# Prompt attention of a hybrid decoder step: values stationary, output in features, two stores moved over stage seams

**Profiler page.** One profiled execution on the slowest core, in us unless ns is written; L12 is line 12 of the kernel. 1 busy time (PEld: TensorE's weight loads), 2 busy tenths in 40 slices (PEclk: granted clock), 3 DMA queues, 4 the chain that ended last, 5 costly groups with the idle time before them and its releaser, 6 DMA issues. The chain is left out here.

```text
span 1679.0 us, 23114 instructions
## 1 busy us (share of the span) xinstructions
PE 1491.6 (89%) x8428; PEld 779.8 (46%) x8429; DVE 884.0 (53%) x2104; ACT 449.6 (27%) x917; POOL 229.6 (14%) x210
## 2 busy tenths in 40 slices
PE   4998999999999989998979989814999999999991
PEld 3764434555644457775546744412333333333330
DVE  2224469999999955444327716863233323333323
ACT  4113451321111144552335532210022222112221
POOL 0001001110000000001131610101122222222221
PEclk9999999999999999999989999956999999999995
DMA  9213112542434250007666266509999999999983
GB/s 353 71 51 90 52 51 76 175 142 78 138 134 143 83 206 1 1 1 324 248 230 246 66 198 195 191 17 335 386 377 381 381 380 379 385 387 379 380 304 88
DMA packets 136609, 340.08 MB, mean 203 GB/s; under 512 B 15777, under 2 KB 26297, under 8 KB 133882
## 3 DMA queue, kind: packets, MB, share of 16 engines
q1 hardware_dynamic: 114714, 234.74, 39.0%
q0 software_dynamic: 21792, 103.95, 17.6%
HBM read 288.35 MB, written 49.78 MB: 201 GB/s over the span
## 5 line engine op out<-in xcount | busy, mean ns | idle before, releaser
L2787 PE MATMUL banks<-arena 128*64 x1008 | 438.8, 595 | 5.0 <-issue 3.3
L2788 PE MATMUL banks<-arena 128*64 128x512 f32 x1008 | 438.9, 595 | 0.0
L1220 PE MATMUL banks<-arena 128*128 128x512 f32 (+2 forms) x896 | 346.5, 544 | 0.9 <-ACT arena L1349 0.9
L2787 PEld LDWEIGHTS banks<-arena 128*64 128x64 f32 x1008 | 136.7, 137 | 282.1 <-issue 282.1
L1506 DVE TENSOR_SCALAR_CACHE_REDUCE arena<-arena 128x384 uint8<-128x384 f32 (+3 forms) x224 | 246.0, 1142 | 3.4
L1220 PEld LDWEIGHTS banks<-arena 128*128 128x128 f32 x896 | 168.6, 191 | 167.6 <-issue 121.3
L2875 DVE TENSOR_TENSOR arena<-arena,banks 128x256 f32<-128x256 f32 x42 | 15.8, 417 | 262.9 <-PE banks L2788 262.9
L2788 PEld LDWEIGHTS banks<-arena 128*64 128x64 f32 x1008 | 136.7, 137 | 0.0
L2838 ACT ACT_TABLE_LOAD x20 | 25.7, 1283 | 281.1 <-PE banks L2788 243.7
L1781 DVE CUSTOM_DVE_ANT_0 arena<-banks,arena 128x512 f32<-128x512 f32 (+3 forms) x96 | 51.5, 575 | 78.8 <-PE banks L1716 78.7
L1739 PEld LDWEIGHTS banks<-arena 128*128 128x128 f32 x576 | 68.0, 192 | 23.5 <-ACT arena L1836 17.8
(11 more groups left out here) (442 smaller groups left out, 1969.8 us busy)
## 6 DMA issues: line engine op xcount, KB each, us to landing
arena<-in_w SPq DMA_DIRECT2D x63, 2048.0 KB, 23.1
arena<-in_ada_w SPq DMA_DIRECT2D x12, 2048.0 KB, 8.1
arena<-in_w_in SPq DMA_DIRECT2D x6, 2048.0 KB, 8.6
arena<-in_ada_final_w SPq DMA_DIRECT2D x4, 2048.0 KB, 8.1
arena<-in_x_prompt SPq DMA_DIRECT2D x4, 1024.0 KB, 8.6
arena<-in_x_prompt SPq DMA_DIRECT2D x8, 512.0 KB, 4.7
tmp_yslot<-arena POOLq DMA_DIRECT2D x8, 512.0 KB, 5.2
tmp_h<-arena POOLq DMA_DIRECT2D x8, 512.0 KB, 3.2
```

What stands on the lines that cost most here:

```text
L1220: ins = pe.matmul(ps[0:m, ring[n] % 2, 0:cols], lhs(a), rhs(a), start=(a == 0), stop=(a == KD - 1))
L2787: pe.matmul(ps[0:HP, bank, :], x[:, 0:HP], Wt[:, bass.ds(at, 1), off:off + width].rearrange("p o a -> p (o a)"), **kw)
L2788: return pe.matmul(ps[HP:P, bank, :], x[:, HP:P], Wt[:, u, off:off + width], **kw)
```

**Timings so far.**

| | us |
|---|---|
| median of 3 runs (1681.84 to 1688.9) | 1685.67 |
| the profiled execution | 1680.76 |
| its span in the profile | 1679.0 |
| TensorE busy in the span | 1491.6 (89%) |
| VectorE busy | 884.0 (53%) |
| ScalarE busy | 449.6 (27%) |
| GpSimd busy | 229.6 (14%) |

**Computes.**

```python
def _select_attend(q, qi, wi, ki_all, q_pos, gather_kv):     # keep the best min(256, L//4) keys per query
    ...
    _, sel = lax.top_k(score, topk)
    ...
    logits = jnp.einsum('bqhgd,bqkhd->bqhgk', qg, k_sel) * (HEAD_DIM ** -0.5)   # 8 query heads, 4 kv heads, 64 wide
    p = jax.nn.softmax(logits, axis=-1)
    o = jnp.einsum('bqhgk,bqkhd->bqhgd', p, v_sel)
    return o.reshape(B, Tq, ATT_WIDTH)
...
    a = _rmsnorm(attend(q, k, v, qi, wi, ki), attn_out_g)        # over the 512 attention features of a token
    r, s_T = _hgrn2(hq, hf, hi, hg, lb, hg_out_g, s0)
    mix = jnp.einsum('bte,ed->btd', jnp.concatenate([a, r], axis=-1), w_out)
    x = x + gt1 * mix
```

**Patch.** In prompt attention the values (128 keys x 64 features) become the stationary operand and the turned exponentials (128 queries) are streamed; two heads go to the two halves of the output's partitions, so the output has features on the partitions. The turned pieces are ordered with the two heads of a piece next to each other. The softmax sums lie along queries, so their reciprocals are now widened (VectorE), turned by four matmuls with the identity (`spread_out`), copied out by ScalarE (`spread`), and multiplied in by VectorE (`out`); the next tile's first turning waits for that copy. GpSimd squares the output, multiplies it by the norm's gains and folds the squares, and TensorE sums them over partitions at the end of the stage. ScalarE issues the exponentials one head at a time, one unit ahead. `hgrn` no longer turns, copies or squares the prompt's attention rows, and GpSimd no longer scales the projection's weights. The store of the prompt's keys moves from the end of the projection stage into prompt attention, and the last store of the sample attention's output moves into `hgrn`, behind the loads of its values.

```diff
             sp.dma_start(reset, t["k_reset"].broadcast_to([P, T])).then_inc(s["const"], 16)
             sp.dma_start(mask.rearrange("p a b -> p (a b)"), t["k_masks"].bitcast(I32)).then_inc(s["const"], 16)
             sp.dma_start(Q, t["hq"]).then_inc(s["zq"], 16)
-            sp.wait_ge(k.s_att, 16 * DB * HKV)
             sp.dma_start(V[:, 0:NT - 1, :], t["hv"][:, 0:NT - 1, :]).then_inc(s["zv"], 16)
             sp.dma_start(V[0:NS, NT - 1, :], t["hv"][0:NS, NT - 1, :]).then_inc(s["zv"], 16)
+            store_sample_out(sp, k, DB // 2 - 1)
             sp.dma_start(gn, t["hg_out_g"].broadcast_to([P, 512])).then_inc(s["gn"], 16)
             sp.dma_start(S0.rearrange("p s (h e) -> p s h e", e=DK), t["state_hgrn"].rearrange("o s h p e -> p (o s) h e")).then_inc(s["s0"], 16)
             sp.dma_start(G[:, 0:NT - 1, :], t["hg"][:, 0:NT - 1, :]).then_inc(s["zv"], 16)
                 po.wait_ge(s["g"], q + 1)
                 po.tensor_tensor(R[0:r, i, :], R[0:r, i, :], G[0:r, i, :], ALU.mult).then_inc(s["gd"], 1)
 
-            po.wait_ge(k.s_att, 16 * DB * HKV)
-            po.dma_start(A[0:NS, NT - 1, :], t["att"]).then_inc(s["ain"], 16)
             po.wait_ge(k.s_gates, 16)
             po.wait_ge(s["lbv"], 1)
             for h in range(GH):
                 po.tensor_scalar(K[:, h, :], F[:, h, :], noml[:, h:h + 1], oml[:, h:h + 1], ALU.mult, ALU.add).then_inc(s["k"], 1)
+            po.wait_ge(k.s_att, 16 * DB * HKV)
+            po.dma_start(A[0:NS, NT - 1, :], t["att"]).then_inc(s["ain"], 16)
             po.wait_ge(s["zv"], 64)
             expand(0)
             po.wait_ge(s["gn"], 16)
...
+            def turn_samples():
+
+                pe.wait_ge(s["attm"], NQ)
+                pe.wait_ge(s["trc"], NQ)
+                pe.wait_ge(s["ain"], 16)
                 for a in range(4):
-                    ins = pe.transpose(ps[:, turned_at(i), a * P:a * P + r], A[0:r, i, a * P:(a + 1) * P], k.ident[0:r, 0:r])
+                    ins = pe.transpose(ps[:, 0, a * P:a * P + NS], A[0:NS, NT - 1, a * P:(a + 1) * P], k.ident[0:NS, 0:NS])
                 ins.then_inc(s["pt"], 1)
 
...
-                        ins = pe.matmul(ps[0:r, 4 + c, :], turned_to(i)[:, a, 0:r], wa[:, a, c * 512:(c + 1) * 512], start=(a == 0), stop=(a == 3))
+                        ins = pe.matmul(ps[:, 4 + c, :], A[:, i, a * P:(a + 1) * P], wa[:, a, c * 512:(c + 1) * 512], start=(a == 0), stop=(a == 3))
                     ins.then_inc(s["pm"], 1)
 
-            turn_att(0)
+            pe.wait_ge(k.s_wo[2], 64)
             for i in range(NPRE):
-                if i + 1 < NPRE:
-                    turn_att(i + 1)
                 project_att(i)
             pe.wait_ge(s["kin"], GH)
             pe.wait_ge(s["q"], GH)
...
-            def attention_squares(i):
-                r = ROWS[i]
-                if i:
-                    act.wait_ge(s["ssa"], i)
-                if i == NT - 1:
-                    act.wait_ge(s["ain"], 16)
-                act.activation(sqa[0:r, :], A[0:r, i, :], ACT.Square, accum_out=ssa[0:r, i:i + 1]).then_inc(s["ssa"], 1)
...
-            def columns(i):
-                r = ROWS[i]
-                act.wait_ge(s["pt"], i + 1)
-                if i >= 2:
-                    act.wait_ge(s["pm"], 2 * (i - 1))
-                act.activation(turned_to(i)[:, :, 0:r], ps[:, turned_at(i), :].rearrange("p (a n) -> p a n", n=P)[:, :, 0:r], ACT.Copy).then_inc(s["at"], 1)
...
             sp.wait_ge(s["rkv"], 1)
-            store(sp, s["kout"], "k", KC, HKV * HD)
+            k.kout = s["kout"]
...
             mb = ar.view(O_ACCS, PAST + DS)
             rsel = ar.view(O_Z + 3 * 4096, DB, NS)
+            with nc.allow_non_contiguous_dma(reason="512 values"):
+                for x in range(2):
+                    for pp in range(2):
+                        sp.dma_start(gac[x * HD:(x + 1) * HD, 2 * pp:2 * pp + 2], t["attn_out_g"].rearrange("o (pp x g d) -> pp x d (o g)", pp=2, x=2, g=2)[pp, x]).then_inc(s["ga"], 16)
+            store_columns(sp, k, k.kout, "k", KC, HKV * HD)
             sp.dma_start(mb[NS:P, 0:PAST], mb[0:NS, 0:PAST]).then_inc(s["sel"], 16)
...
             for b in range(2):
                 gather_past(po, k, past_keys(ar, b), "cache_k", b, s["past"])
             gather_past(po, k, past_values(ar, 0), "cache_v", 0, s["past"])
+            for i in range(NT - 1):
+                at = tile(4 * i)
+                sq = z[:, at, QC:QC + 512]
+                po.wait_ge(s["o"], i + 1)
+                po.tensor_tensor(sq, A[:, at, :], A[:, at, :], ALU.mult).then_inc(s["po"], 1)
+                if i == 0:
+                    po.wait_ge(s["ga"], 64)
+                po.wait_ge(s["po"], 3 * i + 1)
+                row = A[:, at, :].rearrange("p (a n) -> p a n", n=P)
+                po.tensor_tensor(row, row, gac.unsqueeze(2).broadcast_to([P, GH, P]), ALU.mult).then_inc(s["po"], 1)
+                po.tensor_tensor(sq[:, 0:256], sq[:, 0:256], sq[:, 256:512], ALU.add).then_inc(s["po"], 1)
+                po.wait_ge(s["po"], 3 * i + 3)
+                po.tensor_tensor(sq[:, 0:P], sq[:, 0:P], sq[:, P:2 * P], ALU.add).then_inc(s["sq"], 1)
             po.wait_ge(s["past"], 48)
 
         @block.tensor
...
             def turn(n, q):
 
-                x, c = divmod(q - 2 * first[n], pieces(n))
+                c, x = divmod(q - 2 * first[n], 2)
                 pe.wait_ge(s["e"], 2 * n + x + 1)
                 if q >= 2:
                     pe.wait_ge(s[("pca", "pcd")[q % 2]], q // 2)
+                if n and n % 4 == 0 and q == 2 * first[n]:
+                    pe.wait_ge(s["rbc"], n // 4)
                 for v in range(width(n, c) // P):
                     at = c * 512 + v * P
                     ins = pe.transpose(ps[:, 4 + q % 2, v * P:(v + 1) * P], L[n % 3][:, x, at:at + P], k.ident)
                 ins.then_inc(s["pt"], 1)
 
-            def weigh(n, q):
-                x, c = divmod(q - 2 * first[n], pieces(n))
-                i, h = n // 4, head(n, x)
-                if q == 2 * first[4 * i]:
+            def weigh(n, c):
+
+                m, i, pp = first[n] + c, n // 4, n % 4 // 2
+                if c == 0 and n % 4 == 0:
                     pe.wait_ge(s["ev"], i + 1)
                     if i >= 2:
                         pe.wait_ge(s["o"], i - 1)
-                pe.wait_ge(s[("pca", "pcd")[q % 2]], q // 2 + 1)
+                pe.wait_ge(s["pca"], m + 1)
+                pe.wait_ge(s["pcd"], m + 1)
                 for v in range(width(n, c) // P):
                     u = 4 * c + v
-                    ins = pe.matmul(ps[:, 6 + i % 2, h * HD:(h + 1) * HD], PT[q % 4][:, v, :], z[:, u, VC + (h // 2) * HD:VC + (h // 2 + 1) * HD],
-                                    start=(u == 0), stop=(u == tile(n)))
-                ins.then_inc(s["pv"], 1)
+                    for x in range(2):
+                        kv = VC + (2 * pp + x) * HD
+                        ins = pe.matmul(ps[x * HD:(x + 1) * HD, 6 + i % 2, n % 4 * P:(n % 4 + 1) * P], z[:, u, kv:kv + HD], PT[(2 * m + x) % 4][:, v, :],
+                                        start=(u == 0), stop=(u == tile(n)))
+                ins.then_inc(s["pv"], 2)
+
+            def spread_out(i):
+
+                pe.wait_ge(s["w"], 2 * i + 2)
+                pe.wait_ge(s["pca"], first[4 * i + 4])
+                for a in range(4):
+                    ins = pe.matmul(ps[:, 4, a * P:(a + 1) * P], wide[:, a * P:(a + 1) * P], k.ident, start=True, stop=True)
+                ins.then_inc(s["rb"], 1)
 
             queries(0)
...
                     for d in ahead:
                         logits(n + 2, d)
                     if q:
-                        weigh(owner[q - 2], q - 2)
-                        weigh(owner[q - 1], q - 1)
-            weigh(NU - 1, q)
-            weigh(NU - 1, q + 1)
+                        weigh(*piece[q // 2 - 1])
+                if n % 4 == 3:
+                    spread_out(n // 4)
+            weigh(*piece[-1])
+            pe.wait_ge(s["l"], 2 * first[NU])
+            pe.wait_ge(s["one"], 1)
+            for i in range(NT - 1):
+                pe.wait_ge(s["sq"], i + 1)
+                at = tile(4 * i)
+                ins = pe.matmul(ps[:, 0, at:at + 1], z[:, at, QC:QC + P], ones, start=True, stop=True)
+            ins.then_inc(s["sso"], 1)
 
         @block.vector
...
             def turned(n, q):
-                w = width(n, (q - 2 * first[n]) % pieces(n))
+                w = width(n, (q - 2 * first[n]) // 2)
                 ve.wait_ge(s["pt"], q + 1)
                 if q >= 4:
                     ve.wait_ge(s["pv"], q - 3)
                 ve.tensor_copy(PT[q % 4].rearrange("p a b -> p (a b)")[:, 0:w], ps[:, 5, 0:w]).then_inc(s["pcd"], 1)
 
+            def weights(i):
+
+                ve.wait_ge(s["e"], H * i + H)
+                ve.reciprocal(rden[:, H * i:H * i + H], den[:, H * i:H * i + H]).then_inc(s["rd"], 1)
+                ve.wait_ge(s["rd"], i + 1)
+                if i:
```

(154 more changed lines are left out.)

9 lines of the change are left out of this document (removed).

**After the run.** The kernel now needs 0.63% less time.

| | before | after |
|---|---|---|
| median, us | 1682.95 (6 runs, 1679.23 to 1688.9) | 1672.51 (6 runs, 1670.27 to 1677.79) |
| ratio to before | 1 | 0.9937, 95% interval 0.9914 to 0.9961 |
| span of the profiled execution, us | 1679.0 | 1669.2 |

The change is 10.4 us faster by the medians (1682.95 - 1672.51), 0.63% by the ratio, with an interval from 0.39 to 0.86%. First the groups of instructions by line and form of the kernel after, 590 to 765 us, the answer to the earlier trace rows.

A forecast was written before the change was run, and what follows sets the result against it. The prediction took TensorE as the bound where the change acts; its terms, -35 + 14 + 8 - 6 - 3 = -22 us, led from 1685.7 to 1664 us, 8 times in 10 between 1645 and 1684 us.

The forecast's parts named there:

- TensorE bounds prompt attention: Where the change acts, VectorE and ScalarE wait for TensorE (46.8 and 37.7 us), whose products with the values take 73.9 us.
- Two halves of the array side by side: Prompt attention's products with the values: 135 ns per pair of records, so 73.9 us fall to about 39, 35 us less.
- The rival: The two halves' weight loads do not overlap, each record still takes about 126 ns: about 1697 us; slower overall given 0.07.
- Spreading the reciprocals: On TensorE's path, eight times: four two-pass matmuls, 1 us, then a wait for ScalarE's copy, 0.8 us; 14 us together.
- The stage's end: End of prompt attention: the last tile's way through GpSimd and the sum over partitions add about 4 us.
- Exponentials one unit ahead: ScalarE's exponentials in prompt attention, issued only one unit ahead, cost perhaps 4 us in the short tiles.
- The seams: At stage ends, 4.83 us of SyncE issuing sample attention's last store and about 1 us at the keys' store go: -6.
- The store of the keys: At the seam of the keys' store, about 1 us leaves the path.
- The recurrence, 3 us less: Turnings and copies gone from the recurrence give perhaps 3 us.

**Why the change gained 0.63%, and what the prediction of 1664 us had right and wrong.**

**The main cause.** The kernel went from 1682.95 to 1672.51 us, ratio 0.9937 (0.9914 to 0.9961). Most of that is the two stores that were moved over stage ends: with these alone put back the kernel took 1679.51 us, 7.0 us more, and its ratio of 0.9985 (0.9967 to 1.0002) is not told from the kernel before. The rework of prompt attention, the bulk of the change, made the stage 7.6 us shorter (165.4 to 157.8 us): its products with the values went from 73.9 to 42.3 us, but turning the softmax's reciprocals to the new layout took most of that back. With that division left out the stage took 136.0 us, 21.8 us less. And what was left of the gain was lost behind the stage: in the profile of the kernel with both stores put back, prompt attention took 5.8 us less than before the change (159.6 us), the sample attention 1.7 us more (114.0 after 112.3) and the recurrence 1.7 us more (132.7 after 131.0).

**TensorE bounds prompt attention: right.** ScalarE's copies of the turned pieces waited 38.5 us for TensorE before and 35.6 us after. With the products alone put back to streamed values the stage grew by 20.6 us and TensorE's idle time hardly moved (17.3 to 16.4 us), so most of the saving in the products (20.6 of 31.7 us by the rows) reaches the stage. The order of ScalarE's exponentials does not decide it: with them two units ahead again the stage took 158.6 us.

**Two halves of the array side by side, 35 us less: right in kind, too large.** The rows lost 31.6 us. The prediction took 135 ns for a pair of records from another stage's sets of four; after the change a group of 16 records, eight pairs, fills 1.02 us up to the next group (652.65 to 653.67 us), 128 ns a pair, but short groups pay more: a group of four records fills 0.37 us (742.11 to 742.48), 185 ns a pair. The rival, in which each record still takes 126 ns, did not come. The run with the old products gives 20.6 us for the stage, with part of the difference due to the granted clock. The Trainium skill's page "TensorEngine Tiling (Array Packing)", section Performance Considerations, advises swapping the stationary and the streamed operand and using two column tiles when the streamed side has 64 columns; the trace agrees, with 42.3 us for 73.9. The same section warns that after a fourfold speedup of TensorE the copies out of PSUM may become the bottleneck; no run here has a fourfold one, and with two tiles TensorE led with either form of the products.

**Spreading the reciprocals, 14 us: the step that failed most.** It is 21.8 us by the run without it, 2.7 us for each tile instead of 1.75. The prediction priced the matmuls at 1 us, from records of 64 columns, and the wait for the copy at 0.8. The copy's wait was right (0.78 us), but the matmuls, whose records have 128 columns, took 1.16 us in a usual tile and 2.07 us in the last, and VectorE's widening of the reciprocals held TensorE for another 3.7 us in the last five tiles, which had no term. Together these rows are 19.3 us (10.2, 5.4 and 3.7). The rest is put down to the granted clock, 0.98 in the stage without the division and 0.96 with it, which is argued and not shown: between 693 and 701 us TensorE stood 3.0 us, and behind that a group of eight turnings took 1.91 us instead of 1.09. Not all of those gaps are the division's: 0.39 and 0.78 us are, and the other 1.9 us are a wait for VectorE's pass over the output, which the kernel without the division has too (up to 1.7 us).

**The stage's end, 4 us: right.** From the last product to the next stage's first turning passed 6.2 us, before the change 1.6 us (760.77 to 762.39 us): 4.5 us more, GpSimd's four operations on the last tile and the sums over partitions. What had no term is that the next stage then started slowly: its first sixteen turnings took 3.65 instead of 1.94 us, 1.7 us more.

**Exponentials one unit ahead, 4 us: wrong.** Undoing it moved the stage by 0.8 us the other way, with 5.1 us more idle time of TensorE and a higher granted clock (0.99 instead of 0.96). The exponential of a unit ended in time even in the short tiles: 2.4 us of the waits of TensorE's weight loads ended with one, and TensorE itself stood for none that counts.

**The seams, 6 us: right.** Putting both stores back cost 7.0 us. Before the recurrence TensorE then stood 6.82 us instead of 1.40, because SyncE had to issue eight small stores ahead of the barrier. The store of the keys, forecast at about 1 us, shows as 0.5 us in the start of prompt attention; the rest of the 7.0 us was not assigned.

**The recurrence, 3 us less: wrong in sign.** The turnings and copies of the prompt's rows that left it were forecast to give 3 us, but it took 133.6 instead of 131.0 us. Its start did not shorten (33.0 after 32.7 us from the stage's start to its first attention matmul). Before, TensorE was busy 32.6 us of that; after, it was busy 28.4 us and stood 4.6 us for ScalarE's copies of finished projections out of PSUM:

```profile
871.58 3.70 PE L677 MATMUL banks<-arena 128*128 128x512 f32 x8 [1.42 <-ACT arena L726]
876.92 3.70 PE L677 MATMUL banks<-arena 128*128 128x512 f32 x8 [1.64 <-ACT arena L726]
882.15 14.00 PE L677 MATMUL banks<-arena 128*128 128x512 f32 x32 [1.53 <-ACT arena L726]
```

By these rows an earlier TensorE would have gained little there, as VectorE's preparation of the gates, 28 us of work both times, ended only 0.9 us ahead of that first matmul (895.2 and 896.1 us). The middle grew from 56.7 to 59.7 us with the same matmuls while the granted clock fell from 0.91 to 0.86. Windows of the middle, before and then after:

```profile
907.40:964.10 56.70, 54.59 (x617) 42.79 (x616) 34.50 (x120) 26.95 (x113) 31.42 (x22) 0.91 0.17 63
```
```profile
896.10:955.80 59.70, 57.59 (x617) 45.31 (x617) 34.37 (x119) 22.13 (x97) 31.34 (x22) 0.86 0.15 53
```

TensorE has 617 records in both. A mean of 0.91 over 56.7 us is 10.2 us at 1.2 GHz (56.7 x 0.18), a mean of 0.86 over 59.7 us is 16.7 us (59.7 x 0.28): 6.5 us more at half the clock, an estimate of about 3 us of work. The rows agree: the 64 records with 8 columns took 11.16 instead of 10.16 us, and of the groups behind them one took 1.12 instead of 0.69 us and one 1.85 instead of 1.09. It was no accident of one execution: in the profiles of the four further runs, which share the rework (without the division, with the old products, with the exponentials two units ahead, with the stores put back), the middle took 58.1 to 60.2 us at 0.86 to 0.88. Why the clock stayed down longer there is not shown; no run kept it up. The last part took 40.9 after 41.6 us, but 41.4 to 41.7 in those four runs, so that nothing is shown to have been gained there.

**The sum.** The forecast of -22 us became -10.4. The products gave 3 us less than forecast by their rows, the division took 8 us more, and the recurrence ended 6 us on the other side; the exponentials' 4 us, which did not come due, offset part of it. That the errors went both ways is in part luck. By rows the stage adds up: 31.6 us less in the products, 19.3 more for the division and 4.5 more at the end are -7.8 us, and -7.6 were measured (smaller rows, which moved both ways, are left out). By the runs that undo one part it does not: 20.6 us saved against 21.8 and 4.5 spent would have made the stage 5.7 us longer. In each of those runs the granted clock moved too (0.99 with the old products and 0.98 without the division, against 0.96), so that each price holds only beside the other parts, and these 13 us were not assigned.

**What to carry to other kernels.**

Turning a product's layout also turns its normaliser: price the way of the softmax's sums into the new layout, with every hand-over and bank that it borrows, as carefully as the product, and look for a place for it off the engine that bounds the stage (which no run here tried). At a barrier between stages the small stores are on the path for as long as they take to issue; a store whose source survives the seam can be issued behind it, and this cheap part of the change was worth more than the large one. Work removed from an engine pays only down to what stands next behind it: in the recurrence's start TensorE was busy without a break before the change, and taking its turnings away only let it stand for ScalarE's copies, with VectorE 0.9 us behind.

**What the runs showed of the hardware that was not expected.**

Two groups of 128x64 products side by side reached 128 ns for a pair of records of 128 streamed columns each (16 records in 1.02 us up to the next group), where a single record of 64 columns with a 128-wide stationary operand took 115 ns (16 records from 655.18 to 657.02 us in the run with the old products).

The new idle at the end of prompt attention was followed by slow work in the next stage: the sample attention's first sixteen turnings took 3.65 us after the change and 1.94 us before it. In the kernel after, the clock had fallen already ahead of that idle: from 745.53 us the last tile's eight records for the reciprocals took 2.07 instead of 1.16 us, and the granted clock of 741 to 754.4 us is 0.66 (1.00 for 749 to 762.4 us before). The runs without the division, with the old products and with the exponentials two units ahead show the idle by itself: there the fourteen records of the sums of squares ahead of it still ran fast (1.67 to 1.72 us instead of 3.15), TensorE stood 2.6 to 3.0 us for GpSimd and 1.1 to 1.3 us for the next stage, and the sixteen turnings took 3.65 us each time.
